# Modulation weights of three pieces placed beside the feed-forward input weights, with the feed-forward inputs as straight code

## The diff under test

Before, pieces 0, 1 and 2 stood in the run from mv to ak, piece 5 in fo0, piece 6 in fo1. Now pieces 0 and 1 stand in that run, pieces 5 and 6 in ff0, and piece 2 in ff1; fo0 and fo1 have weight units only. ff0 and ff1 become straight code on TensorE, ScalarE and VectorE. The turns of a piece other than 0 and 7 that is placed by `spread` come two weight units after its last unit (those of piece 6 in fo0, of piece 2 in fo1). The sums of piece 2 now use the buffer in which the row of feed-forward gains is kept, so that row is loaded after piece 2's turns, in fo1. Stages whose code is not shown are unchanged, the S5 stage included.

```diff
--- before.py
+++ after.py
@@ -57,8 +57,9 @@
 
 
 PIECES = ["s5_scale", "s5_shift", "s5_gate", "kv_shift", "kv_scale", "nsa_shift", "nsa_scale", "nsa_gate"]
-MOD_RUNS = [(("mv", "mq", "ik", "iq", "rq", "rk", "rv", "aq", "ak"), (0, 1, 2)), (("fo0",), (5,)), (("fo1",), (6,)),
+MOD_RUNS = [(("mv", "mq", "ik", "iq", "rq", "rk", "rv", "aq", "ak"), (0, 1)), (("ff0",), (5, 6)), (("ff1",), (2,)),
             (("kvn", "nq"), (7,))]
+SUMS_BEFORE = {1: 0, 2: 5}
 MIX_PIECE = 3
 
 
@@ -160,6 +161,9 @@
     return out
 
 
+DUE_TURNS = []
+
+
 def spread(phase, tasks=()):
 
     out, done = [], 0
@@ -171,8 +175,16 @@
             want = -(-len(tasks) * (step[2] + 1) // n)
             out += tasks[done:want]
             done = want
+            for due in DUE_TURNS:
+                due[0] -= 1
+            if DUE_TURNS and DUE_TURNS[0][0] == 0:
+                out += DUE_TURNS.pop(0)[1]
         elif step[2] == KT - 1:
-            out += [("mod_turn", step[1], c) for c in range(4)]
+            turns = [("mod_turn", step[1], c) for c in range(4)]
+            if step[1] in (0, 7):
+                out += turns
+            else:
+                DUE_TURNS.append([2, turns])
     return out
 
 
@@ -245,7 +257,7 @@
 AFTER_MIX = [("turn_mix", j) for j in range(KT // 2)]
 OUT = spread("wo")
 BEFORE_FFN = [("norm", "x1", j) for j in range(KT // 2)]
-FFN_OUT = [spread("fo0"), spread("fo1")]
+FFN = [spread("ff0"), spread("fo0"), spread("ff1"), spread("fo1")]
 BEFORE_S5 = [("norm", "x2", j) for j in range(KT // 2)]
 def with_gate(phase, tag):
 
@@ -264,7 +276,7 @@
 
 SIDE = {}
 _n = 0
-for _steps in (MIXER, "mix", AFTER_MIX, OUT, BEFORE_FFN, *FFN_OUT, BEFORE_S5, S5_GLU, S5_OUT, NSA, NSA_OUT):
+for _steps in (MIXER, "mix", AFTER_MIX, OUT, BEFORE_FFN, *FFN, BEFORE_S5, S5_GLU, S5_OUT, NSA, NSA_OUT):
     if _steps == "mix":
         SIDE.update({_s: _n + _k for _k, _s in enumerate(MIX_TURNS)})
         _n += MIX_LOOPS * len(MIX_TURNS)
@@ -477,9 +489,11 @@
         row, nsa_row = early[:, 0:D], area(80, D)
 
         def sums_of(piece):
-            if piece < MIX_PIECE:
+            if piece < 2:
                 return area(88, D)
-            return early[:, 0:D] if piece < MIX_PIECE + MIX_LOOPS else work[:, 0:4, :].rearrange("p b n -> p (b n)")
+            if piece == 6:
+                return area(96, D)
+            return early[:, 0:D] if piece < 7 else work[:, 0:4, :].rearrange("p b n -> p (b n)")
 
 
 
@@ -684,7 +698,7 @@
                 mm.then_inc(side_done, 1)
 
             T_RHS = {"mk": memT, "mq": hT, "ik": hT, "iq": hT, "aq": hT, "ak": hT, "rq": hT, "rk": hT,
-                     "su": h3T, "sz": h3T, "glu": yT, "kvt": hkvT, "nq": hnT}
+                     "ff0": h2T, "ff1": h2T, "su": h3T, "sz": h3T, "glu": yT, "kvt": hkvT, "nq": hnT}
             N_LHS = {"mv": memT, "av": hT, "rv": hT, "rg": hT, "wo": mixT, "fo0": actT, "fo1": actT, "so": zT,
                      "kvn": hkvT, "nz": hnT, "no": oT}
 
@@ -942,12 +956,8 @@
                 for _, piece, c in MIX_TURNS:
                     mod_turn(piece, c, SIDE[("mod_turn", piece, c)], i)
             steps(AFTER_MIX + OUT + BEFORE_FFN)
-            for part, tiles in enumerate(FF_PARTS):
-                ff = f"ff{part}"
-                with pe.Fori(0, tiles // 4) as i:
-                    for u in range(8):
-                        t_unit(ff, u, h2T, i, 8, 1)
-                steps(FFN_OUT[part])
+            for part in FFN:
+                steps(part)
 
             def prepare(cc):
 
@@ -1156,6 +1166,10 @@
                         copy_bank(phase, 2 * c + t, y[:, t, c * CHUNK:(c + 1) * CHUNK])
                         act.wait_ge(*emptied(B0[phase] + 2 * c + t))
                         square(phase, c, t)
+                elif phase in ("ff0", "ff1") and u % 2:
+                    act.wait_ge(*multiplied(phase, u))
+                    act.activation(work[:, u // 2 % 4, 0:S], stream_bank(B0[phase] + u // 2)[:, 0:S],
+                                   ACT.Silu).then_inc(ff_gate, 1)
                 elif phase == "fo0" and (u + 1) % (FF_PARTS[0] // KG) == 0:
                     act.wait_ge(*multiplied(phase, u))
                     c = u // (FF_PARTS[0] // KG)
@@ -1251,6 +1265,9 @@
                 elif kind == "ret_values" and step[1] == N_RET - 1:
                     act.wait_ge(ret_var, 1)
                     act.activation(stat[:, 48:64], stat[:, 48:64], ACT.Sqrt).then_inc(ret_root, 1)
+                elif kind == "mod_turn" and step[1:] == (2, 3):
+                    act.wait_ge(*written(n))
+                    act.dma_start(row, A["g_post_ffn"].broadcast_to([P, D])).then_inc(rows_landed, 16)
                 elif kind == "s5_rows":
                     act.wait_ge(*written(n))
                     act.activation(aT, side_bank(n)[0:64, 0:2 * P], ACT.Copy).then_inc(done, 1)
@@ -1325,20 +1342,9 @@
             branch_root(0)
             for c in range(NORM_PARTS["x1"]):
                 squares_of_sum("x1", c)
-            act.dma_start(row, A["g_post_ffn"].broadcast_to([P, D])).then_inc(rows_landed, 16)
             steps(BEFORE_FFN)
-            for part, tiles in enumerate(FF_PARTS):
-                ff = f"ff{part}"
-                with act.Fori(0, tiles // 4) as i:
-                    for u in range(8):
-                        g = POS[("unit", ff, u)]
-                        cut(g + LEAD, i, 8)
-                        if u % 2:
-                            act.wait_ge(units_done, i * 16 + (2 * g + 2))
-                            act.activation(work[:, u // 2, 0:S], stream_bank(B0[ff] + u // 2)[:, 0:S],
-                                           ACT.Silu).then_inc(ff_gate, 1)
-                if part == 0:
-                    steps(FFN_OUT[0])
+            for part in FFN[:3]:
+                steps(part)
 
             def load(cc):
 
@@ -1397,7 +1403,7 @@
 
             load(0)
             load(1)
-            steps(FFN_OUT[1])
+            steps(FFN[3])
             branch_root(1)
             for c in range(NORM_PARTS["x2"]):
                 squares_of_sum("x2", c)
@@ -1841,6 +1847,18 @@
                         dve.tensor_tensor(yc, stream_bank(b), yc, ALU.add).then_inc(evacuated[b % 4], 1)
                     for t in range(TT):
                         times_gain(1, c, t)
+                elif phase in ("ff0", "ff1") and u % 2:
+                    k = u // 2
+                    b, tile = B0[phase] + k, k + (phase == "ff1") * FF_PARTS[0]
+                    top_part, low_part = (x[:, k, :] for x in actT)
+                    whole = work[:, k % 4, S:2 * S]
+                    dve.wait_ge(ff_gate, tile + 1)
+                    dve.tensor_tensor(whole, stream_bank(b)[:, S:2 * S], work[:, k % 4, 0:S],
+                                      ALU.mult).then_inc(evacuated[b % 4], 1)
+                    dve.wait_ge(*emptied(b))
+                    dve.tensor_scalar(r32(top_part), whole, 1.0, None, ALU.mult).then_inc(act_hi, 1)
+                    dve.wait_ge(act_hi, tile + 1)
+                    dve.tensor_tensor(r32(low_part), whole, as32(top_part), ALU.subtract).then_inc(act_cut, 1)
                 elif phase == "wo" and u % 4 == 3:
                     for t in range(TT):
                         times_gain(0, u // 4, t)
@@ -1880,10 +1898,8 @@
                     if k == 0 and i is not None:
 
                         dve.wait_ge(side_done, i * 4 + SIDE[("mod_turn", MIX_PIECE, 0)])
-                    elif k == 0 and ("mod_turn", piece - 1, 3) in SIDE:
-                        dve.wait_ge(*written(SIDE[("mod_turn", piece - 1, 3)]))
-                    if k == 0 and piece in (5, 6):
-                        dve.wait_ge(act_cut, sum(FF_PARTS[:piece - 4]))
+                    elif k == 0 and piece in SUMS_BEFORE:
+                        dve.wait_ge(*written(SIDE[("mod_turn", SUMS_BEFORE[piece], 3)]))
                     dve.wait_ge(cut_done, 2 * g if i is None else i * (2 * per) + 2 * g)
                     if k == 0:
                         ins = dve.tensor_scalar(sums, slot, c_act[:, k:k + 1], None, ALU.mult)
@@ -2009,28 +2025,9 @@
             add_branch(0)
             rms("x1", xr, xn)
             steps(BEFORE_FFN)
-            tile0 = 0
-            for part, tiles in enumerate(FF_PARTS):
-                ff = f"ff{part}"
-                with dve.Fori(0, tiles // 4) as i:
-                    for u in range(8):
-                        g = POS[("unit", ff, u)]
-                        cut(g + LEAD, i, 8, 8)
-                        if u % 2 == 0:
-                            continue
-                        k = u // 2
-                        b = B0[ff] + k
-                        top_part, low_part = (x[:, bass.ds(i * 4 + k, 1), :].rearrange("p a t -> p (a t)") for x in actT)
-                        whole = work[:, k, S:2 * S]
-                        dve.wait_ge(ff_gate, i * 4 + (tile0 + k + 1))
-                        dve.tensor_tensor(whole, stream_bank(b)[:, S:2 * S], work[:, k, 0:S],
```

(10 more changed lines are left out.)

## The program it belongs to

```python
# feed-forward of the first block, D_FF = 5632
h2 = rms_norm(x, g_pre_ffn[l])
f_gate, f_up = jnp.split(h2 @ w_ffn_in[l], 2, axis=-1)
y2 = (jax.nn.silu(f_gate) * f_up) @ w_ffn_out[l]
x = x + rms_norm(y2, g_post_ffn[l])
...
# second block; c_act @ kv_mod_w gives two pieces more
c_act = jax.nn.silu(c)
shift, scale, gate = jnp.split(c_act @ mod_w[layer] + mod_b[layer], 3, axis=-1)
h = modulate(rmsnorm(x, norm_g[layer]), shift, scale)
...
x = x + gate[:, None, :] * out
```

## The kernel as it stood

| what | before |
|---|---|
| median of the timed runs | 3320.24 us |
| the profiled execution's own time | 3326.32 us |
| its span in the profile | 3324.5 us |
| TensorE matmuls busy | 3208.9 us (97%) |
| VectorE busy | 2210.9 us (67%) |
| ScalarE busy | 1494.1 us (45%) |
| GpSimd busy | 119.3 us (4%) |
| HBM read | 683.45 MB, 206 GB/s with the writes over the span |
| chain that ended last | TensorE 84%, VectorE 11%, ScalarE 2%, DMA 2%, issue 1% |

### One profiled run, no edit

One profiled execution on the slowest core, in us unless ns is written; L12 is line 12 of the kernel. 1 busy time (PEld: TensorE's weight loads), 2 busy tenths in 40 slices (PEclk: granted clock), 3 DMA queues, 4 the chain that ended last, 5 costly groups with the idle time before them and its releaser, 6 DMA issues.

```text
span 3324.5 us, 57535 instructions
## 1 busy us (share of the span) xinstructions
PE 3208.9 (97%) x21222; PEld 2868.7 (86%) x21222; DVE 2210.9 (67%) x2849; ACT 1494.1 (45%) x2001; POOL 119.3 (4%) x143
## 2 busy tenths in 40 slices
PE   7999999999999998999999999799999999999998
PEld 7898889887878887999889997699997989888876
DVE  5876888665766665454675458999865555677765
ACT  6443433454434445444343333656534533455553
POOL 0000000000000000000000000344100000000000
PEclk9999999999999999999999999899999999999999
DMA  6865777446767774555785568344455466644435
GB/s 221 280 241 196 269 283 251 167 157 221 278 236 269 269 255 163 183 182 181 267 305 183 182 223 315 112 150 145 140 177 183 151 228 249 227 146 146 146 125 179
DMA packets 191445, 688.42 MB, mean 207 GB/s; under 512 B 21904, under 2 KB 26256, under 8 KB 189968
## 3 DMA queue, kind: packets, MB, share of 16 engines
q1 hardware_dynamic: 183744, 669.07, 58.5%
q10 hardware_dynamic: 7504, 16.56, 1.4%
HBM read 683.45 MB, written 2.10 MB: 206 GB/s over the span
## 4 chain that ended last, share of the span: by engine, by line
PE 84%; DVE 11%; ACT 2%; DMA 2%; issue 1%; ACTq 0%; DVEq 0%; SPq 0%
PE psum L672 43%; PE psum L655 33%; DVE ring_parts L1874 3%; PE psum L715 1%; DVE work L2097 1%; DMA ring<-in_stream 1%; DVE arena_high L2102 1%; PE psum L818 1%; PE psum L750 1%; PE psum L682 1%; DVE arena_high L2103 1%; PE psum L702 1%; PE psum L742 1%; PE psum L724 1%; DVE work L2059 1%
## 5 line engine op out<-in xcount | busy, mean ns | idle before, releaser
L1874 DVE TENSOR_TENSOR ring_parts<-ring,hi_parts 128x1024 fp32r<-128x1024 f32 x1002 | 1186.5, 1221 | 386.6 <-ACT hi_parts L1116 376.4
L1116 ACT ACTIVATE hi_parts<-ring 128x1024 fp32r<-128x1024 f32 x1002 | 1024.7, 1056 | 668.4 <-DMA ring<-in_stream 653.5
L655 PE MATMUL psum<-arena_low_parts,hi_parts 128*128 128x256 f32 x6048 | 1122.5, 286 | 1.9 <-DVE ring_parts L1874 1.9
L655 PEld LDWEIGHTS psum<-arena_low_parts,hi_parts 128*128 128x128 f32 x6048 | 956.6, 193 | 14.1 <-issue 9.9
L655 PE MATMUL psum<-arena_low_parts,ring_parts 128*128 128x256 f32 x3088 | 879.0, 285 | 0.0
L672 PE MATMUL psum<-hi_parts,arena_high_parts 128*128 128x512 f32 x2304 | 759.2, 395 | 7.8 <-DVE ring_parts L1874 7.8
L672 PE MATMUL psum<-hi_parts,arena_low_parts 128*128 128x512 f32 x2112 | 696.5, 396 | 12.6 <-DVE ring_parts L1874 5.5
L655 PEld LDWEIGHTS psum<-arena_low_parts,ring_parts 128*128 128x128 f32 x3088 | 597.3, 193 | 0.0
L672 PEld LDWEIGHTS psum<-hi_parts,arena_high_parts 128*128 128x128 f32 x2304 | 434.4, 189 | 100.9 <-DVE ring_parts L1874 9.0
L672 PEld LDWEIGHTS psum<-hi_parts,arena_low_parts 128*128 128x128 f32 x2112 | 401.8, 190 | 99.4 <-issue 8.4
L672 PE MATMUL psum<-ring_parts,arena_low_parts 128*128 128x512 f32 x1216 | 477.6, 393 | 0.0
(11 more groups left out here) (325 smaller groups left out, 2257.4 us busy)
## 6 DMA issues: line engine op xcount, KB each, us to landing
ring<-in_stream SPq DMA_DIRECT2D x1272, 512.0 KB, 3.9
arena_high<-in_mem ACTq DMA_DIRECT2D x2, 1024.0 KB, 5.8
arena_high<-in_x ACTq DMA_DIRECT2D x1, 2048.0 KB, 11.9
arena_low<-in_x ACTq DMA_DIRECT2D x1, 2048.0 KB, 7.7
arena_high<-in_ssm_bc ACTq DMA_DIRECT2D x64, 32.0 KB, 2.4
arena_high<-in_ssm_bc ACTq DMA_DIRECT2D x16, 128.0 KB, 3.2
out<-arena_low SPq DMA_DIRECT2D x4, 512.0 KB, 3.6
arena_high<-in_decay ACTq DMA_DIRECT2D x1, 1024.0 KB, 8.5
```

What stands on the lines that cost most here:

```text
L655: mm = pe.matmul(bank[:, half:half + S], r32(w[:, slot, cols]), r32(x[part][:, k, :]), start=(k == 0 and n == 0), stop=(k == KT - 1 and n ...
L1116: act.activation(r32(hi[:, g % RING, cols]), ring[:, g % RING, cols], ACT.Copy).then_inc(hi_made, 1)
L1874: dve.tensor_tensor(r32(slot), slot, as32(hi[:, g % RING, cols]), ALU.subtract).then_inc(cut_done, 1)
```

## Expected

The prediction took TensorE to bound the kernel almost everywhere, with fo1 stalling on transfers. It summed -10 (fo1), -4 (mixer) and +2 (ff0 stalls) to -12, giving 3308 us, from 3298 to 3321.

## Measured

Run time stayed within half a per cent, down by 0.3%.

| what | after |
|---|---|
| median of 9 timed runs | 3308.45 us (3307.57 to 3310.53) |
| the kernel before beside them, 9 runs | 3319.84 us (3313.39 to 3321.41) |
| ratio after to before | 0.997, 95% interval 0.996 to 0.9979 |
| the profiled execution's own time | 3307.69 us |
| its span | 3305.9 us |

The kernel became 11.4 us faster (0.34%).

A forecast was written before the change was run, and what follows sets the result against it.

The forecast's parts named there:

- Straight code is neutral: ff0 and ff1 as straight code: same instructions per unit as in loops, so no term in the sum.
- fo1 is the stage that stalls, -10 us: From fo1's start to the last modulation sum and residual step: 126.4 us before, 116.5 after, so 10 us less.
- the four turns, taken as 3.5 us: Turns now inside fo1: 3.5 us added to 109 for 20 weight units and about 4 for the last sums.
- the row at 2087.30 us: End of the 126.4 us counted from fo1's start at 1960.9, read as last modulation sum and residual step.
- Transfers alone hold fo1 back: fo1 before the change: 36 units ask for 346 GB/s, it gets 305, and TensorE idles 7.6 us in 119.
- 346 GB/s: Rate fo1 would need for 36 x 1.049 MB in 109 us, said to exceed any stage here.
- The mixer gives 4 us: Mixer's run drops from 48 to 32 modulation units over 73 weight units; 4 us of TensorE's idle time taken back.
- ff0 loses 2 us to VectorE and the ring: ff0 takes 32 modulation units in 48: 304 GB/s, VectorE 220 of 276 us; 2 us of stalls allowed.
- The prediction's other outcome: Late in ff0, VectorE waiting in order cuts weights late: about 17 us lost, mixer gives nothing, 3327 us.
- The number of turns is unchanged: Whole kernel: the change leaves the turn count as it was; no separate term in the sum.
- The row of gains, now loaded in fo1, arrives in time: In fo1, the gain row loads after the turns, about 15 us before its first use.

## Review

### Why the prediction was right in total, and where its terms were wrong

The prediction gave 3308 us as -10 in fo1, -4 in the mixer and +2 for waits in ff0; measured were 3308.45. The main cause of the gain lies in fo1: there TensorE stopped for the modulation units, both for VectorE's sums and for their transfers, while ff0 and ff1 take the same units without a wait. Without any of them fo1 and its tail became 14.4 us shorter; the turns (the narrow matmuls that close a piece) that the change puts inside fo1 took back 6.8, and those inside ff0 cost 5.0. The second cause is the mixer's run, which lost a set of turns with its low clock and 2.3 us of waits. With only fo0 and fo1 relieved the kernel took 3312.06 us, with only the mixer relieved 3316.28, with both 3308.45, with neither but the straight code 3321.72, beside 3320.28 for the kernel before in those runs.

Most of the misses below are the low clock behind the turns, which the sum left out. Stage by stage, from the profile of the kernel with only the straight code to that of the changed kernel:

| stretch | straight code only | changed | difference |
|---|---|---|---|
| start to the mix stage | 749.65 | 739.17 | -10.5 |
| mix stage to ff0 | 564.3 | 564.0 | -0.3 |
| ff0 | 276.5 | 281.5 | +5.0 |
| fo0 with its turns | 134.4 | 135.8 | +1.4 |
| ff1 | 232.0 | 230.4 | -1.6 |
| fo1, to the S5 stage | 147.85 | 140.3 | -7.6 |
| S5 stage to the end | 1215.2 | 1214.8 | -0.5 |

The rows add up to -14.0 us between two single executions; the medians of these two kernels differ by 13.3, and the kernel before beside the changed one by 11.4.

- **Straight code is neutral.** Right: ratio 1.0003, ff0 276.47 us and ff1 232.00 us as in loops.
- **fo1 is the stage that stalls, -10 us.** Right in place, too large: -7.6. That fo1 without modulation units runs at 5.46 us a unit held (108.84 us for 20 in the kernel without turns in it), and the steps behind the last matmul took 3.8 us (2066.54 to 2070.37) where 4 were allowed. The term that was mis-sized is the four turns, taken as 3.5 us: fo1 took 115.6 us with them and 108.84 without, so they cost 6.8. They themselves stretched from 3.5 to 4.28 us, and TensorE then ran at its 1.2 GHz level (granted clock 0.50) for 5 us. With three quarters of the turns' matmuls left out, that stretch ran at 1.00 and fo1 took 109.8 us. In the kernel before, a set of turns stood at the end of fo1, where TensorE was about to wait for the norm anyway; the chain that ended last runs there through VectorE and ScalarE and names no turn. The prediction took the row at 2087.30 us for the last sum; it is VectorE's bias step behind those turns.
- **Transfers alone hold fo1 back.** Half right. The prediction argued from 346 GB/s as more than any stage reaches. Stage means do stay below it, but stretches of a few microseconds reach 355 to 368 GB/s in the changed kernel. The Trainium skill, "DMA: Bandwidth & Descriptors", section "Where 436 GB/s comes from", puts the ceiling of the ports into the on-chip memory at 435 GB/s; the highest stretch here, 425 GB/s over 0.8 us, agrees with it as a ceiling. And with VectorE's sums cut to a sixteenth and the same units transferred, the kernel before took 5.5 us less. Both queues fed the same stall.
- **The mixer gives 4 us.** The total is too small and the waits too large. The prediction took the 4 us from TensorE's idle time, and that fell by 2.3 (10.2 us in the straight-code kernel, 7.9 with piece 2 moved out). The stretch as a whole fell by 10.5 us. Two sets of turns stand there instead of three, which the prediction put at nothing: 3.5 us are the matmuls of the set that is gone to a later stage, so 7.0 net. The low clock around a set is the next part: in the straight-code kernel the turns at 241.5 us took 4.26 us instead of 3.46, the small step behind them 1.92 instead of 0.86 and the next weight unit 7.17 instead of 5.75, 3.3 us together. About 1.4 us are left without a row that shows them; matmul ends are modelled, and short waits may hide in busy time.
- **ff0 loses 2 us to VectorE and the ring.** Wrong in mechanism and too small. ff0 shows no wait at all; its 5.0 us are 3.47 of turns and 1.58 of low clock behind them (21 units in 122.54 us instead of 120.96). The prediction's other outcome, VectorE cutting weights late in ff0 for 17 us, did not come: 217 us of VectorE's work in 281.5 left TensorE busy throughout. Only with the turns shortened did TensorE idle there, 0.8 us, at two transfers.
- **The number of turns is unchanged.** Right, but where they stand matters: each set in a dense stretch of these stages costs 4.9 to 6.8 us, 3.5 for the turns and 1.4 to 3.3 for the clock. fo0's +1.4 and ff1's -1.6 are the price of one low stretch (granted clock 0.66 over 5 us in both kernels), moved from the start of ff1 into fo0.
- **The row of gains, now loaded in fo1, arrives in time.** Right: TensorE waited for nothing in fo1, and VectorE there and in the tail for no transfer.

So the total came out by luck: the mixer gave 3 us more, fo1 2.4 us less than forecast, and nothing in the prediction tied the two together. What carried it was the right place of the stall and an ff0 that takes the units without waiting.

### What to carry to other kernels

Ask of a stage not only whether each queue's average fits, but how many side units stand beside each weight unit: 16 beside 24 ran without loss here, 16 beside 20 stalled every few units, 32 beside 48 of the slower kind (5.76 us) cost no wait, or 0.8 us with the turns shortened. Price a burst of narrow matmuls in the middle of a dense stage with the low clock behind it: here 32 of them cost 4.9 to 6.8 us where they alone take 3.5, and 8 of them brought no low clock. Look first for a place where TensorE is about to wait anyway; the end of fo1 in the kernel before was one. Before adding up two profiles, see whether either execution lies far from its kernel's median.

### What the runs showed of the hardware

TensorE's granted clock fell without an idle gap: 32 matmuls of one column each, 3.5 us in which the profile calls TensorE busy, were followed in ff0, fo0 and fo1 of the changed kernel by about 5 us at 0.50 to 0.66; with 8 of them in 0.8 us the same stretches ran at 1.00. The Trainium skill, "TensorE: Matmul & The Clock Gate", Part 1, says that half rate is the default state and that activity releases it; the trace agrees in that the full clock was back after those 5 us of wide matmuls, and here it had fallen behind narrow ones with no idle time before. The three stretches at 1.00 in place of the low ones, with the 2.7 us saved in each set of turns, made the kernel 13.7 us shorter than 3308.45.
